# One input in four contiguous blocks: regrouping the first load of a hybrid decoder layer

### What is the reference?

```python
proj = x @ w_in                              # x: (1, 2048, 1024), w_in: (1024, 3088)
gq, gk, gv, gg, ga, sq, sk, sv, sg, mq, mg = _split_cols(proj)
log_a = jax.nn.log_sigmoid((ga @ w_a2 + b_a).astype(jnp.float32)) / GLA_GATE_NORM
o_gla = _gla(gq, gk, gv, log_a)              # chunked linear attention, then an RMS norm per head
o_sb = _stick_breaking(sq, sk, sv)           # strictly causal
o_mem = _mem_attn(mq, mem, w_mkv)            # softmax over 256 memory tokens
mix = concat(o_gla * silu(gg), o_sb * silu(sg), o_mem * silu(mg))
x = _layer_norm(ALPHA * x + mix @ w_out, ln_g, ln_b)
```

### What was edited?

The eight pieces come in four transfers of 1, 2, 2 and 3 pieces. The host lays the input out so that each of the four blocks is one stretch in DRAM, with the values of one partition side by side. The blocks of two pieces land in the two halves of `x_raw`, the first block in `fac_late`, the last in `k_all`. The load of mq into the first half waits for the second block to be split, that of sq into the second half for the third. The loops that round, split and multiply are as before, over four blocks.

```diff
--- before.py
+++ after.py
@@ -47,6 +47,7 @@
 
 D_COLS = {"mq": MQ, "gk": GK, "gq": GQ, "sq": SQ}
 GATE_COLS = [GG, GG + 2 * P, SG, MG]
+CHUNKS = [(0, 1), (1, 3), (3, 5), (5, 8)]
 X_OWN = 2
 GATED_AT = 3
 HALF, LO_ROW, BIAS_ROW = P // 2, 2 * RANK, 3 * RANK
@@ -74,7 +75,6 @@
                 end_decay, mem_out, inverse, o_sb, state, k_all, all_banks, late_ps):
 
 
-    CHUNKS = [(0, 1), (1, 2), (2, 3), (3, 4), (4, 6), (6, 8)]
     NC = len(CHUNKS)
     UNITS = ["sv", "gk", "gq", "mq", "sq", "km", "vm", "sk", "gv0"]
     ITEMS = ["gq", "mq", "sq", "mem", "km", "vm", "wk", "gv0", "next"]
@@ -83,7 +83,7 @@
     ACT_TAKES = ["sv", "mq", "sq", "km", "sk"]
     DVE_TAKES = ["gk", "sv", "gq", "mq", "sq", "km", "vm", "sk", "gv0"]
 
-    LANDS = {"gq": (2, None), "mq": (0, "chunk 1"), "sq": (1, "chunk 3"), "mem": (2, "gq"), "km": (0, "mq"), "vm": (1, "sq"),
+    LANDS = {"gq": (2, None), "mq": (0, "chunk 1"), "sq": (1, "chunk 2"), "mem": (2, "gq"), "km": (0, "mq"), "vm": (1, "sq"),
              "wk": (0, "km"), "gv0": (1, "vm"), "next": (0, "wk")}
 
     READER = {"mem": "gq", "km": "mq", "vm": "sq", "gv0": "km", "next": "vm"}
@@ -108,8 +108,7 @@
         spare = k_all[:, :, :, :].rearrange("p n i c -> p (n i c)")
         fac = (spare[:, 0:NF * W].rearrange("p (l c) -> p l c", c=W), fac_late[:, :, :])
         qk = spare[:, NF * W:NF * W + TILES * 2 * W].rearrange("p (s c) -> p s c", s=TILES)
-        chunk_at = [x_raw[:, 0, 0:XW], x_raw[:, 0, XW:2 * XW], x_raw[:, 1, 0:XW], x_raw[:, 1, XW:2 * XW], fac_late[:, :, :].rearrange("p l c -> p (l c)"),
-                    spare]
+        chunk_at = [fac_late[:, :, :].rearrange("p l c -> p (l c)"), x_raw[:, 0], x_raw[:, 1], spare]
         mq_pad = [k[:, 1] for k in (k_both, k_lo)]
         km = [v_both[:, 1].rearrange("p i h b d -> p (i h b d)")[:, part * 2 * OWN:(part + 1) * 2 * OWN].rearrange("p (a t) -> p a t", a=2)
               for part in range(2)]
@@ -218,7 +217,10 @@
         @block.sync
         def _(sp):
             for c in range(NC):
-                sp.dma_start(chunk_raw(c), ins["first"][:, slice(*CHUNKS[c]), :]).then_inc(chunk_loaded[c], 16)
+                first, end = CHUNKS[c]
+                size = (end - first) * XW
+                block_ = ins["first"][first * XW * P:end * XW * P].rearrange("(p n) -> p n", n=size)
+                sp.dma_start(chunk_at[c][:, 0:size], block_).then_inc(chunk_loaded[c], 16)
             sp.wait_ge(dec_padded, 1)
             sp.dma_start(w2[0:2 * RANK + 1, :], ins["w_low"]).then_inc(dec_loaded, 16)
             for name in ITEMS:
@@ -1901,7 +1903,7 @@
 
 
 SHAPES = {
-    "first": (P, KC, XW), "xT": (NPRE, P, KC, OWN), "memT": (P, KC, N_MEM), "x_pre": (NPRE, P, 2, D), "x_own": (P, TILES, D),
+    "first": (P * KC * XW,), "xT": (NPRE, P, KC, OWN), "memT": (P, KC, N_MEM), "x_pre": (NPRE, P, 2, D), "x_own": (P, TILES, D),
     "w_own": (len(D_COLS), P, 2 * D), "w_gate": (len(GATE_COLS), P, 2 * D), "w_mem": (2, P, 2 * D), "w_gv": (2, P, 2 * D),
     "w_k": (P, 2 * D), "w_decay": (STACK, GLA_H * DK), "w_low": (2 * RANK + 1, GLA_H * DK),
     "gla_norm_w": (1, DV), "w_out": (P, KC, D), "ln_g": (1, D), "ln_b": (1, D),
@@ -1982,7 +1984,8 @@
     for c in range(CORES):
         pairs = [x[(c - j) * OWN:(c - j + 1) * OWN] if j <= c else np.zeros((OWN, D), x.dtype) for j in range(NPAIR)]
         by_tile = [pair.reshape(2, P, D).transpose(1, 0, 2) for pair in pairs]
-        own = {"first": np.concatenate([rows(pairs[0].T), rows(vka)], axis=2), "xT": np.stack([rows(pair.T) for pair in pairs[1:]]), "x_pre": np.stack(by_tile[1:]), "x_own": by_tile[0]}
+        first = np.concatenate([rows(pairs[0].T), rows(vka)], axis=2)
+        own = {"first": np.concatenate([first[:, at:end].reshape(-1) for at, end in CHUNKS]), "xT": np.stack([rows(pair.T) for pair in pairs[1:]]), "x_pre": np.stack(by_tile[1:]), "x_own": by_tile[0]}
         maps.append({f"in_{name}": np.ascontiguousarray(v) for name, v in {**shared, **own}.items()})
     return maps
```

### What does the profiler show before the change?

How to read it: one execution, slowest core, us unless ns; L and a number is a source line. 1 busy time by engine, 2 the same in 40 slices (tenths; PEclk the granted TensorE clock), 3 DMA queues, 4 the chain that set the end, 5 groups by cost and what they waited for, 6 DMA issues and landing times.

```text
span 370.1 us, 7107 instructions; the slowest of 8 cores (367.5 to 370.1 us)
## 1 busy us (share of the span) xinstructions
PE 352.8 (95%) x2850; PEld 345.0 (93%) x2850; DVE 283.0 (76%) x506; ACT 209.7 (57%) x394; POOL 61.1 (17%) x67
## 2 busy tenths in 40 slices
PE   3899999999999999999999999999999999999991
PEld 3899999999999999999999999999999999898881
DVE  2659999876878768677686777968997988886556
ACT  4477687663555453454534545447498889682301
POOL 8501000022000000000000004507641413100002
PEclk9999999999999999999999999999999999999997
DMA  7987333302030030300203002333388297930003
GB/s 181 327 292 226 121 117 113 115 19 108 4 113 2 2 114 2 113 2 2 114 2 115 1 9 106 115 115 112 117 259 283 94 301 224 309 124 2 0 2 114
DMA packets 6959, 41.57 MB, mean 112 GB/s; under 512 B 892, under 2 KB 1294, under 8 KB 2574
## 3 DMA queue, kind: packets, MB, share of 16 engines
q1 hardware_dynamic: 6350, 40.06, 32.5%
q10 hardware_dynamic: 576, 1.05, 0.7%
HBM read 40.06 MB, written 1.05 MB: 111 GB/s over the span
## 4 chain that ended last, share of the span: by engine, by line
PE 59%; DVE 11%; ACT 4%; DMA 2%; issue 1%; DVEq 0%; ACTq 0%
PE bank L1634 37%; PE bank L1818 5%; PE bank L1668 4%; PE bank L1657 3%; PE bank L1752 3%; DMA x_raw<-in_x_pre 2%; PE bank L1648 2%; PE bank L1649 2%; DVE x_lo L1406 2%; PE bank L1776 1%; DVE bank L1395 1%; DVE x_lo L1508 1%; ACT x_hi L1156 1%; DVE prod L1319 1%; DVE keep L1378 1%
## 5 line engine op out<-in xcount | busy, mean ns | idle before, releaser
L1634 PE MATMUL bank<-wvka_hi,x_hi 128*128 128x272 f32 (+1 forms) x224 | 65.2, 291 | 0.0
L1634 PE MATMUL bank<-wvka_hi,x_lo 128*128 128x272 f32 (+1 forms) x224 | 63.9, 285 | 0.0
L1634 PE MATMUL bank<-wvka_lo,x_hi 128*128 128x272 f32 (+1 forms) x224 | 63.8, 285 | 0.0
L1339 DVE TENSOR_TENSOR wT_lo<-bank,wT_hi 128x512 fp32r<-128x512 f32 (+1 forms) x32 | 21.6, 673 | 32.3 <-ACT wT_hi L1062 32.1
L1031 ACT ACTIVATE keep<-bank 128x512 f32<-128x512 f32 x28 | 16.7, 597 | 50.8 <-PE bank L1649 50.8
L1634 PEld LDWEIGHTS bank<-wvka_hi,x_lo 128*128 128x128 f32 x224 | 42.3, 189 | 0.0
L1634 PEld LDWEIGHTS bank<-wvka_hi,x_hi 128*128 128x128 f32 x224 | 42.3, 189 | 0.0
L1634 PEld LDWEIGHTS bank<-wvka_lo,x_hi 128*128 128x128 f32 x224 | 42.3, 189 | 0.0
L1323 DVE TENSOR_TENSOR_SCAN prod<-keep,carry 128x256 f32<-128x256 f32 x56 | 38.8, 735 | 0.0
L1062 ACT ACTIVATE wT_hi<-bank 128x512 fp32r<-128x512 f32 (+1 forms) x32 | 18.7, 584 | 34.7 <-PE bank L1657 34.5
L1634 PE MATMUL bank<-x_hi,wk_hi 128*128 128x256 f32 x128 | 36.8, 287 | 0.0
(11 more groups left out here) (314 smaller groups left out, 1113.7 us busy)
## 6 DMA issues: line engine op xcount, KB each, us to landing
x_raw<-in_xT SPq DMA_DIRECT2D x7, 1024.0 KB, 5.9
x_raw<-in_x_pre SPq DMA_DIRECT2D x7, 1024.0 KB, 7.0
x_raw<-in_w_gate SPq DMA_DIRECT2D x4, 1024.0 KB, 5.8
wo_raw<-in_w_out SPq DMA_DIRECT2D x4, 1024.0 KB, 10.2
x_raw<-in_w_gv SPq DMA_DIRECT2D x3, 1024.0 KB, 6.5
x_raw<-in_w_own SPq DMA_DIRECT2D x2, 1024.0 KB, 12.8
x_raw<-in_w_mem SPq DMA_DIRECT2D x2, 1024.0 KB, 6.9
x_raw<-in_first SPq DMA_DIRECT2D x4, 392.0 KB, 6.6
```

Source lines behind the costliest of these rows:

```text
L1339: nc.vector.tensor_tensor(lo, turned, hi.bitcast(F32), ALU.subtract).then_inc(wt_done, 1)
L1634: last = nc.tensor.matmul(out, a, b, start=start, stop=stop)
```

### What were the times without the change?

| | before |
|---|---|
| median of 3 runs | 372.58 us |
| profiled execution, its time | 371.9 us |
| profiled execution, span of its slowest core | 370.1 us |
| PE busy | 352.8 us (95%) |
| DVE busy | 283.0 us (76%) |
| ACT busy | 209.7 us (57%) |
| read from HBM by one core | 40.06 MB |

### What was expected?

It took PE, the matmul engine, to bound the kernel: last landing near 14.4 us plus 8.2 ends the stream at 22.6, 0.8 us later, carried one to one to the kernel's end, giving 373.4 us, range 371.7 to 375.3.

### What happened to the run time?

About level: a run takes 0.34% more time than it did.

| | before | after |
|---|---|---|
| median | 372.70 us (8 runs) | 374.05 us (8 runs) |
| profiled execution, its time | 371.9 us | 373.98 us |
| span of its slowest core | 370.1 us | 372.2 us |
| last landing used (ACT starts on it), median of 8 cores | 15.6 us | 14.9 us |
| end of the stream, median of 8 cores | 21.8 us | 23.8 us |

The ratio of after to before is 1.0034, 95% interval 1.0019 to 1.0048: the change makes the kernel about 1.3 us slower. One execution of before and three of after, in which one die ran at a lower clock, count in the medians and are left out of the ratio.

What follows compares the result with a forecast made beforehand.

Steps and rivals of the forecast that it cites:

- the late half of the mechanism: At the stream's end: the three-piece last block takes ACT and DVE longer, so the stream ends 0.8 us later.
- No idle stretch later absorbs a shift: On PE after the stream: no later idle time hides a shift of its end, which reaches the kernel's end one to one.
- The tail behind the last landing: Last block: PE's third matmul starts 4.1 us after landing, 34 at 0.12 us follow; the stream ends 8.2 us after landing.
- The step from measured rates to a larger block: ACT and DVE: measured times scaled up to 768 and 1,584 columns, 0.84 and 1.51 us on ACT, 1.8 on DVE.
- The last landing: Last block's transfer: one stretch in DRAM raises the rate, so it lands near 14.4 us instead of 16.0.
- Early idle time as hidden: PE early in the stream: the sum gives early idle time no cost; the first piece's 5.6 us wait stays.
- its slow case: The rate does not rise, the last block lands at 16.0 us, early idle keeps PE longer at slow pace: 376 us.

Runs made afterwards that it cites:

- the same with the gap filled: Against the kernel working piece by piece: six more matmuls, into a bank nothing reads, while TensorE waits for the second block; 372.40 us, ratio 0.9979 to before.

### Why was the prediction right, and what it mis-sized?

**The direction and the time.** The prediction said 373.4 us, 0.7 to 0.8 us slower, with a range of 371.7 to 375.3. Measured were 374.05 us and about 1.3 us slower (ratio 1.0034, 1.0019 to 1.0048). The direction and the late half of the mechanism were right: the larger last block is rounded and split for longer before PE can go on, and a shift of the end of the first stream reaches the end of the kernel. The shift of the stream was larger than forecast, 2.0 us in the profiled executions against 0.8. The 1.2 us between them are 0.5 us by a later landing, 0.2 by a longer tail, and about 0.5 by PE's early idle time, which the sum left out. That the time was met more closely than the stream is in part luck, as the medians of the two kernels lie 1.35 us apart and their profiled executions 2.1.

**The main cause.** The regrouping makes ACT and DVE round and split two or three pieces before PE may touch the first of them. This is shown by a run that kept the four large transfers and their layout but let the engines work piece by piece: it took 372.67 us against 373.18 before, and its stream ended at 21.8 us, as before the change, where the changed kernel's ended at 23.8. With the old layout and the four blocks the time was 375.22 us, with the new layout and the six blocks of before 373.47, both against 373.19: it is the blocks and not the layout. What larger transfers cost by themselves stays open, as the work in the first of these runs is finer than it was before the change.

**No idle stretch later absorbs a shift.** It held. From the end of the stream to the end of the span the cores took 346.2 to 348.3 us before and 346.3 to 348.1 after, 347.1 at the median both times.

**The tail behind the last landing.** The time from the last landing to the end of the stream was put at 8.2 us and measured 8.4, on four cores of the changed kernel and on all eight when the blocks were regrouped without the new layout. The step from measured rates to a larger block was good: ACT took 0.85 and 1.51 us for 768 and 1,584 columns, DVE 1.81, against 0.84, 1.51 and 1.8.

**The last landing.** The last block was to land at 14.4 us and came at 14.9 (median of the cores, 14.6 to 15.7). This is the first mis-sized term. The prediction had one stretch in DRAM bring the landing forward by 1.6 us. With the same four transfers it came at 16.0 us from the old layout and at 14.9, 15.2 and 15.6 in the three kernels with the new one (the change, the work piece by piece, the same with the gap filled), so the gain was 0.4 to 1.1 us; with the six blocks of before there was none (15.7 against 15.6).

**Early idle time as hidden.** The prediction let the early idle time cost something only in its slow case; in its sum the last block covered it. This step failed on half of the cores. PE idled 1.3 to 2.5 us before the second block, and then worked longer at its slow starting pace: 32 matmuls of 0.40 us and more against 17.5 (medians). Such matmuls follow each other 0.215 us apart and not 0.12, which makes 1.4 us; with 1.3 us more idle time, less an earlier start of 0.4 (PE's first matmul came at 5.2 us and not at the 5.6 that the prediction kept), it makes 2.3 us, close to the 2.0 that the stream ended later. Four cores ended 0.3 to 0.9 us later than their last block required. This early limit and the late one lay so close together that a run aimed at either alone brought nothing: with a small last block the time was 374.30 us, with small early ones 376.10, against 373.19 before. In the second of these the clock fell too, so it is no clean removal.

The page "TensorE: Matmul & The Clock Gate" of the Trainium skill says, in its section "HAM oscillation — how this bites in real kernels", that waits for data between short groups of matmuls put TensorE back to its half clock. The trace agrees, with waits that are shorter than those of the page's own case: in the run with three small early blocks, the slowest core waited 0.96 and 1.26 us between 17 and 20.1 us; its granted clock was 0.90 from 18 to 21 us and 0.53 from 21 to 24, which is the 1.2 GHz level for most of the second stretch, and its stream ended 1.5 us later behind its last landing than on cores whose clock stood. On one of those cores, waits of 0.83 and 1.26 us at the same place were not followed by a lower clock.

### What carries over to other kernels?

The size of a transfer and the size of the work done on it are two choices. Where transfers are made larger, let the preparing engines still release a landed block in the smallest pieces that the matrix engine can begin with; here that alone made the difference between a stream that ends at 23.8 us and one that ends at 21.8.

When two limits in a chain are nearly as late as each other, undoing one shows nothing, and it would be a mistake to call it innocent: undo both before judging. And an idle gap in front of a matrix engine costs its own length and, when the pace falls, something again; count the long matmuls, not only the gaps.

### What did the runs show of the hardware that was not expected?

- Idle gaps under 2 us on PE were followed by the half clock on some cores and not on others. With the new layout and the old blocks, a core that had idled 1.86 us had a granted clock of 0.63, 0.50 and 0.73 in the next three stretches of 3 us and ended its stream at 25.1 us; a core of the same execution that idled 1.70 us at one wait ended at 22.2. What decides it was not settled.
- At the start of a kernel the column of the granted clock shows 1.00 while the matmuls are 0.215 us apart, the same spacing as later under a granted clock of 0.50. The spacing is the better witness there.
- One stretch in DRAM was worth 0.4 to 1.1 us at the last landing with four blocks (14.9 to 15.6 us in three kernels against 16.0) and nothing with six. Each value is the median of the cores of one execution, three kernels with the same transfers already differ by 0.7 us, and the reason stays open. The page "DMA: Bandwidth & Descriptors" of the Trainium skill (section "Bandwidth") advises transfers of 1 MiB and more for three quarters of the peak rate. Regrouping alone, from 392 and 784 KB up to 1,176 KB, showed no gain here: its last landing was 16.0 us against 15.6. It is a weak test, as only the last of the four transfers is over 1 MiB.
